# Layer norms of a decoder layer in two VectorE operations with a row scalar and a tile, and the gating bias as one bf16 product

### What is the reference?

```python
def _layernorm(x, g, b):
    mu = jnp.mean(xf, axis=-1, keepdims=True)
    var = jnp.mean(jnp.square(xf - mu), axis=-1, keepdims=True)
    y = (xf - mu) * lax.rsqrt(var + LN_EPS)
    return y * g + b

def _spatial_gating(z, ln_g, ln_b, w_s, b_s):          # z: 2 x 512 features
    u, v = z[..., :SGU_WIDTH], z[..., SGU_WIDTH:]
    v = _layernorm(v, ln_g, ln_b)
    v = v.reshape(B, S // CHUNK, CHUNK, SGU_GROUPS, SGU_GROUP_DIM)   # chunks of 128, 4 groups of 128
    w = jnp.where(causal[None], w_s, 0)
    sv = jnp.einsum('gts,bnsgc->bntgc', w, v) + b_s.T[None, None, :, :, None]
    return u * sv.reshape(B, S, SGU_WIDTH)

h = x * (1 + scale1) + shift1                          # shift, scale, gate: from c, one row per sequence
proj = h @ w_in                                        # 1024 -> 2560: q, k, v, u, s
attn_out = diff_attention(q, k, v)                     # 4 heads, two causal softmaxes each
sgu_out = _spatial_gating(gelu(proj[..., 1536:]), ...)
mix = concatenate([attn_out, sgu_out]) @ w_o
x = _layernorm(ALPHA * x + gate1 * mix, ln1_g, ln1_b)
h2 = x * (1 + scale2) + shift2
ffn = (silu(h2 @ w_gate) * (h2 @ w_up)) @ w_down       # 1024 -> 2816 -> 1024
x = _layernorm(ALPHA * x + gate2 * ffn, ln2_g, ln2_b)
```

### What does the change do?

Layer norms of 1024 features: with r = (var + eps)^(-1/2), the tile becomes ((x - mean) * g) * r + b instead of (x * r - mean * r) * g + b. Each bracket is one `scalar_tensor_tensor` of VectorE, which takes a tile, one scalar per row and a second tile. The first of them needs no r, so it stands ahead of the wait for GpSimd. The scalar -mean*rstd and ScalarE's pass over the tile are gone, for all 64 tiles. The gating norm takes the same form: two operations of 512 columns instead of three.

Gating bias: before, for each of the 4 groups, one bf16 product with `WT` and one float32 product of a row of ones (1 partition) with 128 columns of the bias. Now the bias is split once, at the start, into three bf16 rows that sum to it (8 operations of VectorE on 3 partitions), and one bf16 product of 3 partitions x 512 columns opens the bank; the 4 products with `WT` add to it. PE waits for `vln` only at the first of these 4.

```diff
@@ tensor_program, a2b_dep
-                pe.wait_ge(sem("param"), at("param", "sgub"))
-            pe.wait_ge(sem("vln"), at("vln", (gb, tt)))
+                pe.wait_ge(sem("sgub"), at("sgub"))
+
+            pe.matmul(bank[:, :], ones_b[0:3, :], sgub3, start=True, stop=False)
             for q in range(4):
-                pe.matmul(bank[:, q * 128:(q + 1) * 128], vln[:, q * 128:(q + 1) * 128], WT[:, q, :], start=True, stop=False)
-                mm = pe.matmul(bank[:, q * 128:(q + 1) * 128], ones_f[0:1, :], sgub[0:1, q * 128:(q + 1) * 128],
-                               start=False, stop=True)
+                mm = pe.matmul(bank[:, q * 128:(q + 1) * 128], vln[:, q * 128:(q + 1) * 128], WT[:, q, :], start=False, stop=(q == 3))
+                if q == 0:
+                    mm._wait_ge(sem("vln"), at("vln", (gb, tt)))
@@ scalar_program: a4 (b_ln alike, for ln2)
-            xr = xbuf[xslot("a4", gb, tt)]
-            a = act.activation(out=xr[:], in_=xr[:], func=AF.Identity, scale=small2[:, 15:16], bias=small2[:, 14:15])
-            a._wait_ge(sem("ln1"), at("ln1", (gb, tt, "nmr")))
-            up(a, "ln1n", (gb, tt))
+            pass
@@ vector_program, before the first tile
+        part = [Pt[1][0][0:3, :], Pt[1][1][0:3, :], qT[0:3, 0, :]]
+        rest = [sgub[:], fin[0][0][0:3, :], fin[0][1][0:3, :]]
+        for k in range(3):
+            i = v.tensor_copy(out=part[k], in_=rest[k])
...
+            if k < 2:
+                v.wait_ge(sem("sgpart"), at("sgpart", ("part", k)))
+                up(v.tensor_tensor(out=rest[k + 1], in0=rest[k], in1=part[k], op=ALU.subtract), "sgpart", ("rest", k + 1))
...
+        up(v.tensor_scalar(out=acc[0], in0=part[0], scalar1=ident_f[0:3, 0:1], scalar2=None, op0=ALU.mult), "sgpart", "acc0")
...
+        up(v.scalar_tensor_tensor(out=sgub3, in0=part[2], scalar=ident_f[0:3, 2:3], in1=acc[1], op0=ALU.mult, op1=ALU.add), "sgub")
@@ vector_program, a4 (b_ln alike, for ln2)
+            up(v.scalar_tensor_tensor(out=xr[:], in0=xr[:], scalar=small2[:, 12:13], in1=ln1g[:], op0=ALU.subtract, op1=ALU.mult),
+               "ln1", (gb, tt, "g"))
+            v.wait_ge(sem("ln1"), at("ln1", (gb, tt, "g")))
             v.wait_ge(sem("ln1pow"), at("ln1pow", (gb, tt)))
-            up(v.tensor_scalar(out=small2[:, 14:15], in0=small2[:, 12:13], scalar1=small2[:, 15:16], scalar2=-1.0,
-                               op0=ALU.mult, op1=ALU.mult), "ln1", (gb, tt, "nmr"))
-            v.wait_ge(sem("ln1n"), at("ln1n", (gb, tt)))
-            up(v.tensor_tensor(out=xr[:], in0=xr[:], in1=ln1g[:], op=ALU.mult), "ln1", (gb, tt, "g"))
-            v.wait_ge(sem("ln1"), at("ln1", (gb, tt, "g")))
-            up(v.tensor_tensor(out=xr[:], in0=xr[:], in1=ln1b[:], op=ALU.add), "x1", (gb, tt))
+            up(v.scalar_tensor_tensor(out=xr[:], in0=xr[:], scalar=small2[:, 15:16], in1=ln1b[:], op0=ALU.mult, op1=ALU.add),
+               "x1", (gb, tt))
@@ vector_program, a2b_mm
+            up(v.scalar_tensor_tensor(out=gsv[:], in0=gsv[:], scalar=small[:, 12:13], in1=sglg[:], op0=ALU.subtract, op1=ALU.mult),
+               "sgln", (gb, tt, "g"))
+            v.wait_ge(sem("sgln"), at("sgln", (gb, tt, "g")))
             v.wait_ge(sem("sgpow"), at("sgpow", (gb, tt)))
-            up(v.tensor_scalar(out=gsv[:], in0=gsv[:], scalar1=small[:, 12:13], scalar2=small[:, 15:16],
-                               op0=ALU.subtract, op1=ALU.mult), "sgln", (gb, tt, "n"))
...
-            up(v.tensor_tensor(out=vln[:], in0=gsv[:], in1=sglb[:], op=ALU.add), "vln", (gb, tt))
+            up(v.scalar_tensor_tensor(out=vln[:], in0=gsv[:], scalar=small[:, 15:16], in1=sglb[:], op0=ALU.mult, op1=ALU.add),
+               "vln", (gb, tt))
```

More of the change, by code:

```diff
@@ L760, in b_ffn @@
                 up(a, "sg", fn)
-        def b_ln(blk, tt):
-            xr = xr2[tt % 2]
-            a = act.activation(out=xr[:], in_=xr[:], func=AF.Identity, scale=smallB[:, 15:16], bias=smallB[:, 14:15])
-            a._wait_ge(sem("ln2"), at("ln2", (blk, tt, "nmr")))
-            up(a, "ln2n", (blk, tt))
-        order_b(b_tr, b_ffn, lambda blk, tt: None, b_ln)
+        order_b(b_tr, b_ffn, lambda blk, tt: None, lambda blk, tt: None)
     def vector_program():
@@ L822, in vector_program @@
             up(v.tensor_tensor(out=WT[:, g, :], in0=WTf[:, g, :], in1=tri_f[:], op=ALU.mult), "WT", g)
+        part = [Pt[1][0][0:3, :], Pt[1][1][0:3, :], qT[0:3, 0, :]]
+        rest = [sgub[:], fin[0][0][0:3, :], fin[0][1][0:3, :]]
+        for k in range(3):
+            i = v.tensor_copy(out=part[k], in_=rest[k])
+            if k > 0:
+                i._wait_ge(sem("sgpart"), at("sgpart", ("rest", k)))
+            up(i, "sgpart", ("part", k))
+            if k < 2:
+                v.wait_ge(sem("sgpart"), at("sgpart", ("part", k)))
+                up(v.tensor_tensor(out=rest[k + 1], in0=rest[k], in1=part[k], op=ALU.subtract), "sgpart", ("rest", k + 1))
+        acc = [fin[0][2][0:3, :], fin[0][3][0:3, :]]
+        v.wait_ge(sem("sgpart"), at("sgpart", ("part", 2)))
+        up(v.tensor_scalar(out=acc[0], in0=part[0], scalar1=ident_f[0:3, 0:1], scalar2=None, op0=ALU.mult), "sgpart", "acc0")
+        v.wait_ge(sem("sgpart"), at("sgpart", "acc0"))
+        up(v.scalar_tensor_tensor(out=acc[1], in0=part[1], scalar=ident_f[0:3, 1:2], in1=acc[0], op0=ALU.mult, op1=ALU.add),
+           "sgpart", "acc1")
+        v.wait_ge(sem("sgpart"), at("sgpart", "acc1"))
+        up(v.scalar_tensor_tensor(out=sgub3, in0=part[2], scalar=ident_f[0:3, 2:3], in1=acc[1], op0=ALU.mult, op1=ALU.add), "sgub")
         up(v.tensor_scalar(out=gs[:], in0=gs[:], scalar1=1.0 - LAM_INIT, scalar2=None, op0=ALU.mult), "lam", "gs")
@@ L1151, in sync_program @@
             up(sp.dma_start(out=dst, in_=src), "param", None, 16)
-        up(sp.dma_start(out=sgub[:], in_=sgb_d[0:1, :]), "param", None, 16)
+        up(sp.dma_start(out=sgub[:], in_=sgb_d[0:1, :].partition_broadcast(3)), "param", None, 16)
         up(sp.dma_start(out=WTf, in_=sgwT_d.rearrange("g s t -> s g t")), "param", None, 16)
```

19 lines of the change are left out of this document (8 added, 11 removed).

### What does the profiler show before the change?

The page is one execution under the profiler, slowest core; times in us unless marked ns, Lnnn a source line. Parts: engine busy times, 40 slices in busy tenths (PEclk is TensorE's granted clock), DMA queues, the critical chain, the costliest instruction groups (busy, mean ns, idle before and its releaser), DMA issues.

```text
span 2492.2 us, 28514 instructions; the slowest of 8 cores (2481.9 to 2492.2 us)
## 1 busy us (share of the span) xinstructions
PE 2121.5 (85%) x9352; PEld 923.2 (37%) x9352; DVE 943.7 (38%) x2004; ACT 902.6 (36%) x1773; POOL 103.5 (4%) x165
## 2 busy tenths in 40 slices
PE   3687977887887868778878876999999999999998
PEld 1333423423423324324234223444444444444443
DVE  0133623623511635336126115252534344343524
ACT  0335255265377253562662752121212122121211
POOL 1100000000000000000000201000000000000000
PEclk8676977888888958879888888999999999999999
DMA  9922401101101101101011917420202011111101
GB/s 159 179 34 60 111 0 43 60 1 43 60 1 34 68 1 60 43 34 69 1 43 60 137 33 134 102 93 9 93 9 93 31 71 41 61 51 51 60 26 51
DMA packets 74905, 143.96 MB, mean 58 GB/s; under 512 B 5503, under 2 KB 45313, under 8 KB 74766
## 3 DMA queue, kind: packets, MB, share of 16 engines
q1 hardware_dynamic: 30974, 104.91, 12.1%
q0 software_dynamic: 43792, 37.23, 10.8%
HBM read 145.79 MB, written 33.55 MB: 72 GB/s over the span
## 4 chain that ended last, share of the span: by engine, by line
PE 58%; DVE 16%; ACT 12%; issue 7%; DMA 3%; POOL 2%; DVEq 0%; ACTq 0%; POOLq 0%
PE bank L559 11%; PE bank L554 11%; PE bank L498 6%; PE bank L571 6%; PE bank L410 5%; PE bank L500 5%; PE bank L383 4%; PE bank L458 3%; ACT P L717 3%; PE bank L463 2%; PE bank L434 2%; ACT hT L612 2%; DMA w_in_sb<-w_in 2%; ACT fin L683 2%; DVE fin L938 1%
## 5 line engine op out<-in xcount | busy, mean ns | idle before, releaser
L554 PE MATMUL bank<-h2T,wg_sb 128*128 128x512 bf16 x1408 | 334.3, 380 | 8.0 <-DVE ytmp L841 6.3
L559 PE MATMUL bank<-h2T,wu_sb 128*128 128x512 bf16 x1408 | 333.7, 380 | 6.2 <-DVE gT L1000 6.2
L717 ACT ACTIVATE P<-bank 128x512 bf16<-128x512 f32 (+3 forms) x640 | 300.4, 537 | 100.8 <-PE bank L458 100.7
L498 PE MATMUL bank<-P,V 128*128 128x512 bf16 (+3 forms) x640 | 256.2, 405 | 64.0 <-ACT P L717 39.7
L571 PE MATMUL bank<-wd_sb,gT 128*128 128x512 bf16 x1408 | 308.8, 379 | 0.1
L1000 DVE TENSOR_TENSOR gT<-bank,sg 128x512 bf16<-128x512 f32 x176 | 120.9, 690 | 434.5 <-PE bank L559 434.5
L758 ACT ACTIVATE sg<-bank 128x512 f32<-128x512 f32 x176 | 104.2, 596 | 456.7 <-PE bank L554 440.0
L500 PE MATMUL bank<-P,ones_b 128*128 128x512 bf16 (+3 forms) x640 | 254.6, 403 | 0.0
L410 PE MATMUL bank<-w_in_sb,hT 128*128 128x512 bf16 x1024 | 240.1, 396 | 0.0
L554 PEld LDWEIGHTS bank<-h2T,wg_sb 128*128 128x128 bf16 x1408 | 137.4, 98 | 177.0 <-issue 13.4
L559 PEld LDWEIGHTS bank<-h2T,wu_sb 128*128 128x128 bf16 x1408 | 137.6, 98 | 175.2 <-issue 11.4
(11 more groups left out here) (118 smaller groups left out, 1998.6 us busy)
## 6 DMA issues: line engine op xcount, KB each, us to landing
xbuf<-x SPq DMA_DIRECT2D x64, 512.0 KB, 4.8
y<-xbuf SPq DMA_DIRECT2D x32, 512.0 KB, 2.6
xt<-y SPq DMA_DIRECT2D x32, 512.0 KB, 4.6
xr<-y SPq DMA_DIRECT2D x32, 512.0 KB, 3.5
y<-xr SPq DMA_DIRECT2D x32, 512.0 KB, 2.7
wg_sb<-w_gate POOLq DMA_DIRECT2D x11, 512.0 KB, 25.8
wu_sb<-w_up POOLq DMA_DIRECT2D x11, 512.0 KB, 29.0
wd_sb<-w_down POOLq DMA_DIRECT2D x11, 512.0 KB, 24.6
```

Source lines behind the costliest of these rows:

```text
L498: pe.matmul(banks[4 + c][:, q0:512], V[:, kt, h * 128:(h + 1) * 128], pt[:, q0:512], start=(kt == 0), stop=(kt == nkt - 1))
L554: mm = pe.matmul(banks[bg][:, :], wg[f // 2][:, kc, (f % 2) * 128:(f % 2 + 1) * 128], h2T[:, kc, :], start=(kc == 0), stop=(kc == 7))
L559: mm = pe.matmul(banks[bu][:, :], wu[f // 2][:, kc, (f % 2) * 128:(f % 2 + 1) * 128], h2T[:, kc, :], start=(kc == 0), stop=(kc == 7))
L717: a = act.activation(out=Pt[c][pi][:, q0:512], in_=banks[pi * 2 + c][:, q0:512], func=AF.Exp, scale=0.125)
```

### What were the times without the change?

| | |
|---|---|
| median of 3 runs | 2492.3 us (2490.36 to 2708.71) |
| profiled execution, its own time | 2493.28 us |
| span of its slowest core (core 6) | 2492.2 us; all cores 2481.9 to 2492.2 us |
| mean granted TensorE clock, per core | 0.878 to 0.885 |
| busy, share of the span | PE 85%, PE weight load 37%, DVE 38%, ACT 36%, POOL 4% |
| instructions | PE 9352, DVE 2004, ACT 1773, POOL 165 |
| phase A | from 0 to about 1531 us; the 8 sections take 53 to 84 us each |
| phase B | from about 1531 us to the end |

### What was expected?

VectorE's chain was taken to bound the sections of blocks 2 to 7, PE those of blocks 0 and 1. Savings 84 + 17 + 6.6 + 10.3 + 2.2 = 120 us gave 2372 us against the median; range 2352 to 2410.

### Did it help?

The edit saved 5.4% of the run time.

| | before | after |
|---|---|---|
| median | 2491.3 us (4 runs) | 2356.7 us (4 runs) |
| ratio, 95% interval | | 0.946 (0.9439 to 0.9482) |
| profiled execution: span of the slowest core | 2492.2 | 2354.3 |
| mean granted TensorE clock, per core | 0.878 to 0.885 | 0.891 to 0.902 |
| PE / DVE / ACT / POOL busy | 85 / 38 / 36 / 4% | 86 / 39 / 36 / 8% |

The forecast was 2372, in a range of 2352 to 2410. The gain is 135 us against 120 forecast.

The account below looks back on a forecast made before the run.

Parts of the forecast that it names:

- The walk: Block 3's section retraced step by step, PE at full clock: first scores at 60.8, or 61.0 with `kT`, against 76.91 us.
- So I add 2 x 1.7 = 3.4: Blocks 2 to 7: two half-clock groups added per section, giving 64.4 us against 78.4; 14.0 saved each, 84 in six.
- Blocks 0 and 1: Their sections, bound by PE, save only the gating product: 3 x 1.84 + 2.9 = 8.4 us each, 17 together.
- The gating product: Per tile on PE: 0.45 us instead of 2.29, or 0.9 at half clock; saves 1.84, 2.9 in the last tile.
- The price of the long operation: VectorE's two-tile operation with a scalar per row, at 1024 columns in the norms: 1.28 us.
- rival (d): Slower: the long operation costs 3.4 us, lengthening norms in the sections and phase B; 2610 us; chance 3%.
- Rival (a): In all 96 norms GpSimd's power ends only behind the first long operation, second about 0.6 later; 2395 us; chance 25%.
- Rival (b): Gained time goes to the clock: four more half-clock groups per section, 41 us less gained; 2413 us; chance 15% (2385 to 2415).
- (c): VectorE did not hold the sections; there only the gating product is gained; 2445 us; 7%, shared with other failures.
- Tail: Three whole norms on VectorE ahead of the product PE waits for: 3 x 2.2 = 6.6 us saved.
- Phase B: Changes of block gain 10.3 us together, the last norm at the kernel's end 2.2; nothing gained within a block.
- The start: Splitting the bias, 5.9 us, hides behind PE's 6.21 us wait for weights: costs nothing, or up to 0.5 us.

Follow-up runs that it names:

- seven products: The changed kernel with the opening bf16 product of the gating bias issued seven times, six of them overwritten: 2408.3 us, ratio 0.9669.
- the power first: The changed kernel, but VectorE waits for GpSimd's power before each norm's first long operation instead of the second: 2374.75 us, 2392.92 in a second execution, ratio 0.9576.
- three operations: The changed kernel, but each norm of 1024 features has three VectorE operations behind the power, still without ScalarE's pass: 2387.1 us, ratio 0.9584.
- the empty wait: The changed kernel, but ScalarE in phase A waits for each first layer norm's end where its pass stood, doing nothing there: 2413.7 us, ratio 0.969.
- its own experiment: The changed kernel with the old second layer norm of phase B given back on both engines: 2369.9 us, ratio 0.9522.

### What of the prediction held and what did not

**The walk was right, the addition to it wrong.** Walked at the full clock the section took 61.0; measured 61.96 in block 3. Its steps: a4(2) at 23.1 (23.1 measured), mm(1) 26.6 (26.6), dep(0) 33.5 (33.5), a4(3) 35.5 (35.6), mm(2) 38.9 (39.1), dep(1) 45.9 (46.0), mm(3) 47.9 (48.7), first scores 61.0 (62.0). The missing 1.0 is 0.8 at mm(3) and 0.2 in the last tile; of the 0.8, 0.53 is a wait for the rotation, and with the second operation behind the rotation, where the late power holds nothing up, that wait is gone. Part of the agreement is luck: a4(0) was walked with 5.1 and took 4.9, so VectorE had a4(1)'s second half at 15.4, not 15.7, and its norm, 0.3 longer than walked, still ended at 22.3 (22.2). **The failed step is "So I add 2 x 1.7 = 3.4"** for two half-clock groups in each section. In block 3 there are none, a4(3) takes 3.61 and mm(3) 7.07, and in all six sections together there is one. With 62.2 instead of 64.4 the six sections saved 97 (94 in the mean of the cores), not 84. The 3.4 was taken from block 1, whose gating was still 2.29 long, and it is near what such groups cost before in these sections (3.6 each): in effect the forecast left that loss standing, and it went. Why it went stays open. The runs with seven products and with the power first each bring back a 5.30 at a4(3), with 3.27 and 3.01 us from the transposes to it; with three operations it is 3.40, and a4(3) takes 5.11 in one section and 3.61 in five. Equal sections of one kernel had 0.88 and 0.96.

**Blocks 0 and 1** saved 11.8 (from the first group of mm to the first score product, 60.3 to 48.5) and 12.9 instead of 8.4. Block 1's section took 91.3 before, more than the 84 given as the longest. PE's four gating tiles are the 8.4; most of the rest is groups at the half clock again, 9.65 to 7.07 in block 0 and twice 8.77 to 7.07 in block 1. That block 1 is "bound by PE" was too simple: with the product alone its section saved only 7.3, and 2.6 with the norms alone.

**The gating product.** Forecast 0.45; measured 0.74 at the full clock in block 3 (592.34 to 593.08) and 0.53 in block 1 (268.03 to 268.56):

```profile
268.33 0.40 PE L435 MATMUL bank<-WT,vln 128*128 128x128 bf16 x4
268.56 3.62 PE L384 MATMUL bank<-w_o_sb,catT 128*128 128x512 bf16 x16
```

The opening product takes 0.30 in both, where 0.22 was taken. The four narrow ones take 0.23, as forecast, in both: they start 0.06 apart. In block 3 another 0.2 passes behind them before a4(3) begins, with one opening product; with seven it does not (814.12 to 814.36). What holds a4(3) there is not shown.

**The price of the long operation** was right: 1275 to 1285 ns in 128 of them, forecast 1.28. The first starts 0.07 behind the tiny one, not 0.15. The 1.04 ns per column that rival (d) reads from the earlier trace rows is not in them, since 751 and 1225 belong to different scalars and differ by 0.93 per column; the changed kernel's 743 and 1275 do give 1.04.

**Rival (a) was true, and at 0.4 instead of 0.6 per norm.** It had 25%, and its mechanism came true where the forecast's did not: the forecast let the power finish beside the long operation. Its price was too high, 3.2 per section (2395) where the walk is missed by 1.0 in all. That the total still lies within 15 us of 2372 is in part luck: the forecast left out this 1.0 and put about 3 too much per section on the clock, and the two errors have opposite signs. The Trainium skill's rule, which the prediction put beside this rival, held.

**Rival (b)** was refuted with its sign: the clock rose from 0.90 to 0.97 in the section instead of taking the time back. **(c)** is refuted by the 98 us that the norms add to the bias product alone, **(d)** by the 1.28.

**ScalarE's wait** was in the walk only as 1.42 at a4(1) and 0.9 for `qT`. The run with the empty wait shows 9.3 us per section for a wait that ends 1.0 later than the old pass, where the whole change gained 16. What the old wait cost by itself no run shows.

**Tail** saved 4.3 (1374.07, the second `ytmp`, to 1406.59 is 32.5; 36.8 before) instead of 6.6: the three stretches from one tile's products on VectorE to the next tile's became 1.75, 0.87 and 1.54 shorter, where each norm is 1.9 shorter. In the second, PE waits 8.17 for tiles stored and read back (6.14 before), which takes up a good part of the gain. **Phase B** gave 13.4 in the trace and 13 in its own experiment for 12.5 forecast, and the third gate and up group has no wait; from the last tiny operation to the end of the last norm pass 3.15 us, 5.02 before, 1.9 less for 2.2. **The start** was hidden as forecast: the first group of mm begins at 106.08, against 106.66. **Attention** between the sections is unchanged: its six stretches sum to 570.8, 570.8 and 573.0 on cores 0, 3 and 7 before, 572.6, 569.9 and 573.1 now, and to 0.6 more than before in the mean of all cores.
